# The causal mask of differential attention: from an added matmul to a multiplication on Pool

**Trace summary.** The page is one execution under the profiler, slowest core; times in us unless marked ns, Lnnn a source line. Parts: engine busy times, 40 slices in busy tenths (PEclk is TensorE's granted clock), DMA queues, the critical chain, the costliest instruction groups (busy, mean ns, idle before and its releaser), DMA issues.

```text
span 3179.9 us, 49061 instructions; the slowest of 8 cores (3164.2 to 3179.9 us)
## 1 busy us (share of the span) xinstructions
PE 3054.3 (96%) x17100; PEld 1522.1 (48%) x17100; DVE 1550.0 (49%) x2431; ACT 1066.2 (34%) x1904; POOL 677.6 (21%) x604
## 2 busy tenths in 40 slices
PE   5888899999989999999999999999999999999998
PEld 2445566666555444444444444444444444444443
DVE  6777555555553115766665222156666640002454
ACT  4676666666674222122222011022222211112111
POOL 4512200000001330122222111122222221211333
PEclk9999999999999999999999999999999999999999
DMA  7321211110333787545454788745454457777652
GB/s 208 97 56 38 43 22 35 22 35 7 74 116 100 193 202 189 103 86 92 81 93 79 172 170 178 154 97 93 82 92 85 88 105 141 149 154 157 206 162 100
DMA packets 86367, 346.23 MB, mean 109 GB/s; under 512 B 9104, under 2 KB 17552, under 8 KB 70128
## 3 DMA queue, kind: packets, MB, share of 16 engines
q0 software_dynamic: 28768, 177.68, 32.7%
q1 hardware_dynamic: 57360, 165.42, 15.8%
HBM read 455.72 MB, written 64.49 MB: 164 GB/s over the span
## 4 chain that ended last, share of the span: by engine, by line
PE 87%; DVE 5%; issue 3%; DMA 2%; ACT 2%; SPq 1%; DVEq 0%; POOL 0%; ACTq 0%; POOLq 0%
PE psall L790 31%; PE psall L832 18%; PE psall L603 7%; PE psall L738 7%; PE psall L852 6%; PE psall L688 4%; PE psall L669 3%; PE psall L623 3%; PE psall L770 3%; DMA arena<-xT 1%; DVE arena L1094 1%; PE psall L870 1%; DMA arena<-w_down 1%; DVE arena L1141 1%; PE psall L612 1%
## 5 line engine op out<-in xcount | busy, mean ns | idle before, releaser
L790 PE MATMUL psall<-arena 128*128 128x512 bf16 x4592 | 993.1, 379 | 4.5 <-DVE arena L1244 4.5
L790 PEld LDWEIGHTS psall<-arena 128*128 128x128 bf16 x4592 | 449.6, 98 | 547.8 <-issue 7.5
L832 PE MATMUL psall<-arena 128*128 128x512 bf16 x2816 | 610.0, 380 | 3.9 <-DMA arena<-w_down 3.9
L603 PE MATMUL psall<-arena 128*128 128x512 bf16 x1600 | 482.7, 383 | 10.2 <-DVE arena L1094 8.6
L832 PEld LDWEIGHTS psall<-arena 128*128 128x128 bf16 x2816 | 275.9, 98 | 337.6 <-issue 6.5
L987 ACT ACTIVATE arena<-psall 128x512 f32<-128x512 f32 x246 | 146.9, 597 | 669.6 <-PE psall L790 666.0
L942 ACT ACTIVATE arena<-psall 128x512 bf16<-128x512 f32 (+3 forms) x640 | 320.4, 534 | 133.7 <-PE psall L673 64.3
L1333 DVE TENSOR_TENSOR arena<-psall,arena 128x512 f32<-128x512 f32 x64 | 41.3, 686 | 519.6 <-PE psall L832 519.6
L852 PE MATMUL psall<-arena 128*128 128x512 bf16 x1024 | 228.7, 382 | 3.9 <-DMA arena<-vbuf 3.9
L688 PE MATMUL psall<-arena 128*128 128x129 bf16 x2176 | 226.9, 221 | 1.9 <-DVE arena L1166 0.6
L669 PE MATMUL psall<-arena 128*128 128x512 bf16 (+3 forms) x640 | 223.2, 350 | 4.0 <-ACT arena L942 2.2
(11 more groups left out here) (164 smaller groups left out, 3246.1 us busy)
## 6 DMA issues: line engine op xcount, KB each, us to landing
arena<-hbuf SPq DMA_DIRECT2D x96, 512.0 KB, 9.2
arena<-w_gate POOLq DMA_DIRECT2D x44, 1024.0 KB, 8.1
arena<-w_up POOLq DMA_DIRECT2D x44, 1024.0 KB, 8.1
arena<-w_down POOLq DMA_DIRECT2D x64, 704.0 KB, 8.3
hbuf<-arena SPq DMA_DIRECT2D x64, 512.0 KB, 8.1
arena<-w_in POOLq DMA_DIRECT2D x17, 1024.0 KB, 8.5
arena<-xT SPq DMA_DIRECT2D x16, 1024.0 KB, 9.3
arena<-xT SPq DMA_DIRECT2D x32, 512.0 KB, 6.3
```

Of the source, the lines that this page charges most:

```text
L603: mm = pe.matmul(ps[b], lhsT=wB[wi % 3][:, k, c0:c0 + 128], rhs=uT[:, k, tc * 512:tc * 512 + 512], start=k == 0, stop=k == 15)
L790: mm = pe.matmul(ps[bank], lhsT=weights[:, k0 + k, c0:c0 + 128], rhs=u[:, k, :], start=first and k == 0, stop=done and k == 7, skip_group_ ...
L832: mm = pe.matmul(ps[bb[t]], lhsT=wd[q % 3][:, f % 22, :], rhs=aT[:, f, t * 512:t * 512 + 512], start=f == 0, stop=f == NF - 1)
```

**Starting point.**

| what | value |
|---|---|
| median of 3 runs | 3186.61 us (3183.88 to 3664.41) |
| profiled execution | 3181.45 us, span of the slowest core 3179.9 us |
| spans of the 8 cores | 3164.2 to 3179.9 us |
| TensorE busy | 3054.3 us (96% of the span) |
| VectorE, ScalarE, Pool busy | 1550.0, 1066.2, 677.6 us |
| chain that ended last | TensorE 87%, VectorE 5%, issue 3%, DMA 2%, ScalarE 2% |
| mask matmuls (line 673) | 256, from 371.0 to 983.6 us |
| value matmuls (line 688) | 2176, from 375.6 to 984.4 us |

**Computes.**

```python
def diff_attention(q, k, v, lam, slopes):
    def one_block(args):
        qblk, n = args                                               # (B,BLOCK,H,2,D)
        q_pos = n * BLOCK + jnp.arange(BLOCK)
        dist = (q_pos[:, None] - key_pos[None, :]).astype(jnp.float32)   # (BLOCK, S)
        sc = jnp.einsum('bqhcd,bkhcd->bhcqk', qblk, k,
                        preferred_element_type=jnp.float32) * scale
        sc = jnp.where(dist >= 0, sc - slopes[:, None, None, None] * dist, -jnp.inf)
        pr = jax.nn.softmax(sc, axis=-1)                             # (B,H,2,BLOCK,S)
        attn = pr[:, :, 0] - lam * pr[:, :, 1]
        return jnp.einsum('bhqk,bkhe->bqhe', attn, v32)
```

**Change tried.** For a tile on the diagonal the score matmul stands alone; the second matmul, which added -30000 above the diagonal through an identity, is gone. The table `maskb` holds ones and zeros in its place. After ScalarE's exponential Pool multiplies the first 128 columns of the tile by it, in place, and a new semaphore `s_mask` lets the value matmuls of these tiles go; those of the other tiles wait for the exponential as before.

```diff
@@ -548,7 +548,7 @@
 
         s_vm, s_vout = sem("s_vm"), sem("s_vout")
 
-        s_sc, s_add, s_exp, s_val = sem("s_sc"), sem("s_add"), sem("s_exp"), sem("s_val")
+        s_sc, s_add, s_exp, s_mask, s_val = sem("s_sc"), sem("s_add"), sem("s_exp"), sem("s_mask"), sem("s_val")
 
         s_den, s_rec, s_oev = sem("s_den"), sem("s_rec"), sem("s_oev")
         s_ltp, s_yst = sem("s_ltp"), sem("s_yst")
@@ -666,12 +666,8 @@
                         w.wait_ge(*free[b])
                         w.wait_ge(s_fin, ch_of[('dk', h), c] + 1)
                         w.wait_ge(d_aug[h % 2], 64 * (h // 2 + 1))
-                        mm = pe.matmul(ps[b][:, 0:N], lhsT=dk[h % 2][m][:, j * 128:j * 128 + 128], rhs=dq[h % 2][m][:, q0:q0 + N],
-                                       start=True, stop=j < 4 * c, skip_group_check=True)
-                        if j >= 4 * c:
-                            w.wait_ge(d_cb, 16)
-                            mm = pe.matmul(ps[b][:, 0:128], lhsT=ident, rhs=maskb, start=False, stop=True, skip_group_check=True)
-                        mm.then_inc(s_sc, 1)
+                        pe.matmul(ps[b][:, 0:N], lhsT=dk[h % 2][m][:, j * 128:j * 128 + 128], rhs=dq[h % 2][m][:, q0:q0 + N],
+                                  start=True, stop=True).then_inc(s_sc, 1)
                         free[b] = (s_exp, i + 1)
                     elif kind == 'val':
                         i, h, c, m, j = p[1:]
@@ -683,7 +679,10 @@
                             w.wait_ge(*free[ob + 1])
                             w.wait_ge(s_vout, vc_of['dv', h // 2, 7] + 1)
                             w.wait_ge(s_vones, 2 + 2 * (h // 2 + 1))
-                        w.wait_ge(s_exp, i + 1)
+                        if j >= 4 * c:
+                            w.wait_ge(s_mask, (h * 4 + c) * 8 + m * 4 + j - 4 * c + 1)
+                        else:
+                            w.wait_ge(s_exp, i + 1)
                         for q in range(jk, 4):
                             mm = pe.matmul(O[:, q, 0:129], lhsT=ebuf[i % 6][:, (q - jk) * 128:(q - jk) * 128 + 128],
                                            rhs=V[:, j, 0:129], start=j == 0 and q % 2 == 0, stop=j == 4 * c + q,
@@ -1391,6 +1390,12 @@
                         w.wait_ge(s_hia, ch + 1)
                         w.wait_ge(s_ss, ch - 1)
                         pool.tensor_tensor(out=lo[ch % 2], in0=sqn[ch % 2], in1=hi[ch % 2], op=ALU.subtract).then_inc(s_lo, 1)
+                    elif kind == 'score' and p[5] >= 4 * p[3]:
+                        i = p[1]
+                        e = ebuf[i % 6][:, 0:128]
+                        w.wait_ge(d_cb, 16)
+                        w.wait_ge(s_exp, i + 1)
+                        pool.tensor_tensor(out=e, in0=e, in1=maskb, op=ALU.mult).then_inc(s_mask, 1)
                     elif kind == 'ones':
                         pr = p[1]
                         if pr == 0:
@@ -1722,7 +1727,7 @@
         aug[h, 1, 0] = 1.0
         aug[h, 1, 1] = -sl_d[h] * (t % 128)
         aug[h, 1, 2] = -sl_d[h] * 128.0 * ((t // 128) % 4)
-    tb_c = np.concatenate([np.where(q - k >= 0, 0.0, NEG), np.eye(128)], axis=1).astype(np.float32)
+    tb_c = np.concatenate([np.where(q - k >= 0, 1.0, 0.0), np.eye(128)], axis=1).astype(np.float32)
     return (tb_swa.reshape(128, 4096), aug.reshape(48, S), tb_c)
 
 def _pack_consts(g_attn, g_ffn, g_ple, g_ple_out, qn_swa, kn_swa, qn_diff, kn_diff, g_sub, sinks, lq1, lk1, lq2, lk2):
```

**Predicted.** The prediction took TensorE to bound the stage from about 375 to 985 us. It summed 3186.6 - 15 (mask matmuls removed) + 3 (late masks) to about 3174 us, with 3167 to 3187 to hold it 8 times in 10.

**After the run.** About level: a run takes 0.37% more time than it did.

The changed kernel takes 3196.99 us (median) against 3186.61 us, 1.0037 times as long, with a 95% interval from 1.0022 to 1.0051: slower by about 12 us, where 12 us faster had been forecast. Both medians are over all runs, disturbed ones included; the ratio is of the others.

What follows compares the result with a forecast made beforehand.

Steps and rivals of the forecast that it cites:

- That TensorE sets the pace in this stage: From about 375 to 985 us, TensorE sets the pace: busy 73.70 of 75.00 us in a typical stretch, ScalarE 49.40.
- 256 x 0.06 = 15 us, nearly all on the path: TensorE's queue: removing 256 mask matmuls of 128 columns, 0.06 us each, saves 15 us, nearly all on the path.
- Pool's multiplication takes 0.3 to 0.45 us: Pool: 256 added multiplications, estimated at 0.3 to 0.45 us each, about 100 us where Pool is nearly empty.
- The mask is done 1.6 us after the score starts and the value matmuls come 2.4 us after, so it mostly fits; 3 us are given back: Diagonal tiles: mask ready some 1.6 us after score start, values about 2.4 us later than scores; exceptions cost 3 us.
- Pool's weight loads and the last head: Places where the mask's latency doesn't fit: Pool issuing a weight load, and the last head with little filler; within 3 us.
- The way to the slower side: Pool's operation with hand-overs takes over 1 us; 256 diagonal value groups stall TensorE 0.2 us each, 51 us, near 3223 us.

**Why the prediction was wrong.**

The main cause of the slowdown: at the end of each head, the value matmuls of the last three tiles on the causal diagonal follow each other with no scores between, and each group now waits for its own multiplication on Pool. Masking just these 24 tiles of 256 by the old matmul took the attention stage, from its first to its last score matmul, from 623.6 to 610.7 us and the kernel from 1.0037 to 1.0001 of the time before; doing so with 24 other tiles left the stage at 623.7 us.

The stage on one core, in the runs that part the terms:

| kernel | stage, us | ratio to before |
|---|---|---|
| before | 612.8 | 1 |
| changed | 623.6 | 1.0037 |
| no mask at all | 604.8 | 0.9976 |
| no mask, Pool multiplies a spare tile | 604.9 | 0.9971 |
| changed, the old matmul at the ends of heads | 610.7 | 1.0001 |
| changed, the old matmul for 24 other tiles | 623.7 | 1.0048 |

So the change is -8.0 us for the matmuls, nothing measurable for Pool's work as such, and +18.7 us for the wait (623.6 - 604.9): +10.8 us. Of the 18.7, 12.9 came back with the 24 tiles at the ends of heads.

- *That TensorE sets the pace in this stage*: right on average, and not at the places that counted. It was busy 73.70 of 75 us in a typical stretch. But at the end of a head and in its first chunk it runs close behind the engines it waits for: with the mask matmuls left out, waits of 0.27 us for the exponential and 0.29 us for VectorE's copy out of the banks show up there. The change acts at these places too: 11 of the 32 diagonal tiles of a head are in its first chunk or its last three.
- *256 x 0.06 = 15 us, nearly all on the path*: mis-sized. The distance of 0.06 us between starts was read rightly. The Trainium skill, in "TensorE: Matmul & The Clock Gate", "Wait — 56ns, not 53.3ns?", gives 55.6 ns at 128 columns, and the trace agrees (645.64 to 645.70 us). But with the matmuls left out and nothing in their place the stage lost only 8.0 us. Of the missing 6.8 us most went into waits: TensorE stood idle 4.8 us longer than before, and its weight loads ahead of score and value matmuls 6.8 us. What is taken off ahead of a wait for another engine only lengthens that wait.
- *Pool's multiplication takes 0.3 to 0.45 us*: nearly right; median 0.426, mean 0.466 us. And as work it cost nothing that can be measured: aimed at a spare tile, with nobody waiting, it left the stage at 604.9 us, where it was 604.8 without.
- *The mask is done 1.6 us after the score starts and the value matmuls come 2.4 us after, so it mostly fits; 3 us are given back*: this is the step that failed, the overlap at the ends of heads. The 1.6 us were about right (median 1.70 in the second and third chunks). A distance of 2.4 us or nearly so holds in the body of a head, where three scores and filler stand between a tile's score and its values (2.35 to 3.40 us before the change), and there the change did what was forecast: the second chunk of a middle head went from 15.93 to 15.49 us, and eight matmuls at 0.06 us are 0.48. At a head's end the plan is drained: no scores follow, and the filler is used up. For the last three tiles of the second to sixth heads the distance was 1.44, about 1.28 and 1.05 to 1.16 us before the change, which that trace already showed. The prediction named Pool's weight loads and the last head as exceptions, but not the end of every head, and 3 us were too little for it. At such an end the three exponentials finish within 1 us, and Pool needs 0.41 us for each pass, one after another. In heads with a weight load still to issue, Pool does that in between (0.62 us); in the third head the three masks were done 1.86, 2.64 and 2.68 us after the scores' starts. Against the run without a mask the last chunk is 1.9 to 2.1 us longer in the four heads with a weight load there, and 1.6 us in the next two without. Over the eight heads the last chunks are 12 us longer than without a mask; of the rest of the 18.7 us, 4.3 lie in the first chunks (about 2.8 of them at a lower clock that follows two of the ends) and most of what is left in the third chunks of the last two heads, 2.4 us.
- *The way to the slower side*, every diagonal group stalled by 0.2 us: the kernel did go to the slower side, and the spread was not as told. TensorE waited for Pool 28 times, 0.2 to 0.8 us each and 15.1 us in all, and not 256 times; about 10 us of it lay at the ends of heads.

**What to carry to other kernels.**

A hand-over that fits the distance in a pipeline's steady body has to be checked again where the pipeline drains, at the end of each head or tile row: there the distance is only what is still queued, and several hand-overs come one behind the other on the new engine. The price of an instruction taken off the busiest engine is its issue distance only where nothing else releases the next instruction; count those that stand ahead of a wait for another engine as nothing. When one place of a few tiles pays for a change made everywhere, the two forms can be used side by side, as the run with 24 old matmuls shows: it gave back nearly all of the loss, without a gain over the kernel before.

**What the runs showed of the hardware that was not expected.**

Of the seven ends of heads that another head follows, the stalls at two cost more than themselves. In the changed kernel TensorE's granted clock fell to 0.50, its lower level of 1.2 GHz, after the end of the first head on all cores, and after one further end that differs by core. On core 0 it stayed at 1.00 after the second head. (Another fall, in the last head, stands in every run, that of the kernel before too: 0.94 between 900 and 985 us.) Stretches of the changed kernel on core 0 (length, busy us and instructions of PE, PEld, DVE, ACT, POOL, then the granted clock), at the end of the first head, and at the end of the second:

```profile
448.00:450.00 2.00, 0.89 (x7) 0.45 (x7) 0.50 (x2) 0.00 (x0) 1.98 (x5) 0.96 0.59 57
450.00:452.00 2.00, 2.00 (x10) 1.28 (x10) 1.72 (x3) 1.05 (x3) 1.85 (x4) 0.50 0.85 156
452.00:454.00 2.00, 2.00 (x14) 1.46 (x12) 1.13 (x2) 0.57 (x3) 1.33 (x3) 0.68 1.04 221
```

```profile
530.00:532.00 2.00, 0.63 (x9) 0.30 (x6) 1.23 (x2) 0.87 (x4) 1.33 (x3) 1.00 0.00 0
532.00:534.00 2.00, 1.60 (x11) 0.93 (x11) 0.88 (x2) 0.58 (x2) 2.00 (x6) 1.00 0.87 90
```

TensorE had been busy 0.89 of the 2 us before it fell, and in the other case 0.63 of 2 us, and kept its clock. Why one end is followed by a fall and the other isn't, no run shows. On core 0 a head's first chunk takes about 9.26 us after such a fall and 7.84 otherwise, so the two falls are 2.8 us of the 10.8. They came with the waits for Pool at the ends of heads: the kernel before, the two runs in which nobody waits for Pool and the run with the old matmul at the ends of heads have no such fall between the first head and the last; the run with 24 other tiles has two on each core again.
